# A two-layer network kernel on one core: first two stages joined with modulation in place later, and the grouped attention's projections as rounded products of 512 columns

## Chip, cores and metric

The kernel runs on one core of a Trainium2 chip, as one program. The metric is the device time of one launch in microseconds, the median of several runs. A core has a matrix engine (PE, TensorE), three elementwise engines (DVE or VectorE, ACT or ScalarE, POOL or GpSimd) and a queue engine (SP) that only issues DMA transfers here. Each engine works through its own list of instructions in order; they meet only through semaphores. Products go from SBUF into PSUM banks of 128 x 512 fp32 numbers.

## The reference

Two network blocks follow each other on a sequence of 2048 rows of 1024 features, all fp32.

```python
# block 1, once
mod = silu(c) @ w_ada + b_ada                   # 3 x 1024 numbers: shift, scale, gate
h = rms_norm(x, norm_pre) * (1 + scale) + shift
xa, ga, q, k, v, gb = split(h @ w_in)           # recurrence (xa, ga) and dilated attention
...
x = x + gate * rms_norm(concat(ya, yb) @ w_out, norm_post)

# block 2, two layers, latent rows (2048) and context rows (256) side by side
lat = (rms_norm(h, norm_g) * (1 + scale) + shift) @ w_in_2
cx  = the same for the context rows
# one of four branches is grouped attention: 4 query heads and 2 key/value heads of 64
ql = rope(rms_norm(q_l, q_g)); kl = rope(rms_norm(k_l, k_g)); vl = v_l
kc = rms_norm(k_c, k_g); vc = v_c               # context keys: no rotation
```

The outputs of both blocks must agree with fp32 arithmetic, so a product of rounded operands (type fp32r, one pass through PE) is made of three: high x high, high x low and low x high, where high is the rounded operand and low what rounding took away.

## The kernel before

One function writes one stage. In a stage each engine has its list, written out by hand; the stage ends with a barrier over all engines. Nothing reorders the lists.

**Start of block 1.** `stage_first` loads small vectors, makes tables of sines and cosines (DVE and ACT), a softplus polynomial (a chain of small DVE instructions), and the modulation: six groups of 512 columns of `w_ada`, each loaded as two halves (one issued by SP, one by ACT, `load_mod_groups`), each into its own slot (`slots`), multiplied by silu(c) on PE, groups 4 and 5 (the gate) first. Groups 0 to 3 become rows (ACT L323) that PE turns to columns (`turn`, L210); DVE ends the stage with `mods["one"]`, scale and shift per feature. Four of the slots lie in `hT`, so nothing can be written there before. At its end SP has issued loads of the first 8 of 16 tiles of x (ring of `XR` = 8 in `x_rows`).

`stage_norm` then takes the 16 tiles of x in four groups of four: ACT squares each tile with a running sum (L398), DVE makes the mean (L420), POOL the power -1/2 (L407), DVE scales the tile (L428), PE turns the group in 8 steps of four 128 x 128 transposes (L446) into two pairs of banks, and ACT and DVE copy even and odd steps from there into `hT`, multiplying by scale and adding shift on the way (L391, L416). The next two stages use the same function for block 2.

`stage_recurrent` begins with products of all of `hT` with the first weights (`project`, L510, four chunks of 512 rows each 8 x 128 deep), which ACT copies out (L557).

**Grouped attention, projections.** `stage_qkv2` runs once in each of the two layers of block 2. It works in units: first one unit for each 128-row tile with the 256 columns of q (4 heads; 18 tiles in layer 0, 16 in layer 1), then one for each of 18 tiles with the 256 columns of k and v. The weights of each are one group of 256 columns in a ring of two (`env.wring`, loaded by `load_groups`). A unit's product is 8 unrounded fp32 matmuls of 256 columns:

```python
for k in range(KT):
    mm = pe.matmul(ps[u % 4][:, 0:GC], hT[:, k, t * P:(t + 1) * P], w[:, k, :],
                   start=(k == 0), stop=(k == KT - 1))
```

The profile counts each such matmul as two instructions. After a unit ACT squares the heads (L2199), DVE sums by head (L2215) and makes the mean (L2217), POOL the power (L2280), DVE normalizes (L2242), applies the gain (L2250) and the four parts of the rotation (L2253 to L2257), POOL adds them (L2276) into the tile that SP stores (q) or PE turns (k, L2153). ACT then rounds the turned keys (L2186 to L2190) and DVE takes the low parts (L2225, L2226). DVE makes unit u + 1's mean ahead of unit u's normalization, and L2225 and L2226 come for the unit four back. `stage_attend` starts after the barrier.

The rounded products of the other stages (`Split`, L1549) split features in steps of 512 columns: ACT rounds (L1579), DVE subtracts (L1615), and a whole weight group is split once (ACT L1571, DVE L1606).

Of the kernel before, what the change touches and what calls it, by code (L numbers as in the profile page):

```python
# [9 lines left out]
ALU = mybir.AluOpType  # L10
# [113 lines left out]
def stage_first(env, slots, gate, x):  # L124
# [27 lines left out]
    order = (4, 5, 0, 1, 2, 3)  # L152
    with ExitStack() as ctx:
# [11 lines left out]
        levm = env.sb(ctx, "level_masks_in", [P, 2, 6, P // 2])  # L165
        ps = env.banks(ctx, "ps_vec", 1)[0]
        pm = env.banks(ctx, "ps_mod", MG)
        pt = env.banks(ctx, "ps_cols", 1)[0]
        ps2 = pm[3]
# [4 lines left out]
        @block.sync  # L174
        def _(sp):
            sp.dma_start(env.ident[:, :], A["k_ident"]).then_inc(cld.h, 16)
            for name, ap, n in rows:
                t, r = place[name]
                names = "abcd"[:len(ap.shape)]
                flat = ap if len(ap.shape) == 1 else ap.rearrange(f"{' '.join(names)} -> ({' '.join(names)})")  # L180
                sp.dma_start(vr[r:r + n, t, :], flat.rearrange("(r c) -> r c", c=P))\
                  .then_inc((cld if t == 0 and r < NCV else ld).h, 16)
            sp.dma_start(posi[:, :], A["positions"].rearrange("a (t p) -> (a t) p", p=P)).then_inc(ld.h, 16)
            for dst, src in consts:
                sp.dma_start(dst[(slice(None),) * len(dst.shape)], src).then_inc(ld.h, 16)
            load_mod_groups(env, sp, 0, slots, order)
            sp.dma_start(brow[:, :], A["b_ada"][:, 2 * D:].to_broadcast([P, D])).then_inc(bd.h, 16)
            sp.dma_start(mul[:, :], A["norm_post"].to_broadcast([P, D])).then_inc(bd.h, 16)
            for i in range(XR):
                sp.dma_start(x[:, i, :], A["x"][0, i * P:(i + 1) * P, :]).then_inc(env.sem(f"x_loaded{i}").h, 16)  # L190
            env.load_groups(sp, env.next_group + 2)
# [4 lines left out]
        def _(pe):  # L196
# [8 lines left out]
            pe.transpose(ps2[:, 0:NT], posf[:, :], env.ident[0:NT, 0:NT]).then_inc(tr.h, 1)  # L205
# [8 lines left out]
            for g in order:  # L214
                pe.wait_ge(env.sem(f"mod_w{g}").h, 32)
                if g == 3:
                    pe.wait_ge(pr.h, 1)
                for k in range(KT):
                    if g >= 4:
                        mm = pe.matmul(pm[g][:, :], env.csilu[:, k:k + 1].to_broadcast([P, P]), slots[g][:, k, :],  # L220
                                       start=(k == 0), stop=(k == KT - 1))
                    else:

                        for h in range(2):
                            mm = pe.matmul(pm[g][HD * h:HD * (h + 1), h * GC:(h + 1) * GC],
                                           env.csilu[:, k:k + 1].to_broadcast([P, HD]), slots[g][:, k, h * GC:(h + 1) * GC],
                                           start=(k == 0), stop=(k == KT - 1))
                mm.then_inc(mwu.h, 1)
                if 1 <= g <= 3:
                    turn(g - 1)  # L230
# [3 lines left out]
        def _(dve):  # L234
# [15 lines left out]
            dve.tensor_copy(pc[:, :], ps2[:, 0:NT]).then_inc(pr.h, 1)  # L250
# [13 lines left out]
            dve.tensor_scalar(t1[:, :, :], t1[:, :, :], -1.0, PI_F / 2, ALU.mult, ALU.add).then_inc(env.sem("angle_ready").h, 1)  # L264
            dve.wait_ge(env.sem("sines").h, 2)
# [4 lines left out]


# [15 lines left out]

            dve.wait_ge(bd.h, 32)
            for h in range(2):
                sl = slice(h * MC, (h + 1) * MC)  # L290
                dve.wait_ge(mwu.h, 1 + h)
                link(dve.tensor_tensor(gate[:, sl], pm[4 + h][:, :], brow[:, sl], ALU.add))
                link(dve.tensor_tensor(gate[:, sl], gate[:, sl], mul[:, sl], ALU.mult))
            dve.wait_ge(tn.h, 4)
# [7 lines left out]
        def _(act):  # L302
            load_mod_groups(env, act, 1, slots, order)
# [11 lines left out]
            act.activation(env.lb[:, 1, :, :], env.lb[:, 2, :, :], ACT.Sigmoid, scale=-1.0).then_inc(env.sem("lb_done").h, 1)  # L315
            act.wait_ge(env.sem("angle_ready").h, 1)
            act.activation(t1[:, :, :], t1[:, :, :], ACT.Sin).then_inc(env.sem("sines").h, 1)
            act.activation(ang[:, :, :], ang[:, :, :], ACT.Sin).then_inc(env.sem("sines").h, 1)
            for n, g in enumerate(order):
                if g < 4:  # L320
                    act.wait_ge(mwu.h, n + 1)
                    for h in range(2):
                        act.activation(row[0:1, g, h * GC:(h + 1) * GC],  # L323
                                       pm[g][HD * h:HD * h + 1, h * GC:(h + 1) * GC], ACT.Copy).then_inc(rc.h, 1)
        env.sem("act_chain").base += 1
    mwu.base, rc.base, bd.base, tn.base = MG, 8, 32, 4
    for g in range(MG):
        env.sem(f"mod_w{g}").base = 32
# [11 lines left out]


def load_mod_groups(env, eng, half, slots, order):

    ks = slice(half * KT // 2, (half + 1) * KT // 2)
    for g in order:
        eng.dma_start(slots[g][:, ks, :], env.A["w_ada"][0][:, g * MC:(g + 1) * MC].rearrange("(k p) c -> p k c", p=P)[:, ks, :])\
           .then_inc(env.sem(f"mod_w{g}").h, 16)
# [109 lines left out]
def stage_recurrent(env, hT, yaT, sumsq, ya_d):  # L457
# [6 lines left out]
    pm_x, pm_g = env.sem("xa_mm"), env.sem("ga_mm")  # L464
    ab, sd, rt, ix, yd, y2, ss = (env.sem(n) for n in ("decay_done", "decay_sq", "root_done", "gated_in", "ya_done",
                                                       "ya_squared", "ya_summed"))
    with ExitStack() as ctx:
# [83 lines left out]
        def _(act):  # L551
# [13 lines left out]

            for c in range(2):
                for q in range(NCH):
                    take_x(c, q)
            for c in range(CT):
# [36 lines left out]
        def _(dve):  # L606
            link = Link(dve, env.sem("dve_chain"))
            link(dve.memset(xp[:, 0:3], 0.0))
# [34 lines left out]
    for s_, c_ in ((xe, CT * NCH), (ge, CT * NCH), (pm_x, CT * NCH), (pm_g, CT * NCH), (cv, CT), (gm, 2 * CT * NCH),  # L643
# [1454 lines left out]
def stage_qkv2(env, layer, hT, q_d, room, spare, KA, KB, VN, qtiles):  # L2098
# [5 lines left out]

    units = [(0, t, 4) for t in range(qtiles)] + [(1, t, 2) for t in range(WT)]
    NU = len(units)
    NQ, NK = 3, 4
    mmd, nrm, rp, st = env.sem("proj_mm"), env.sem("qk_normed"), env.sem("rope_read"), env.sem("rope_sum")
# [4 lines left out]
    with ExitStack() as ctx:  # L2113
        ss = spare[:, 64 * NT:64 * NT + 12 * NU].rearrange("p (s u h) -> p s u h", s=3, h=4)
        hi = env.sb(ctx, "k_rounded", [P, 2, P], F32R)
        gn = room[:, 8 * CH:8 * CH + 2 * HD].rearrange("p (g e) -> p g e", g=2)
        s2 = env.sb(ctx, "qk_square", [P, 2, GC])
        take, at = {}, 0
        for name, n in (("nn", 2 * GC), ("ta", 2 * GC), ("tb", 2 * GC), ("qn", NQ * 2 * GC), ("nat", NK * GC)):
            take[name] = room[:, at:at + n]  # L2120
            at += n
        ring = lambda name, n: take[name].rearrange("p (r c) -> p r c", r=n)
        nn, ta, tb, qn, nat = ring("nn", 2), ring("ta", 2), ring("tb", 2), ring("qn", NQ), ring("nat", NK)
        cs = spare[:, 0:64 * NT].rearrange("p (i t e) -> p i t e", i=2, t=NT)
# [6 lines left out]
        def _(sp):  # L2131
# [1245 lines left out]
```

## Time and profile before

| what | value |
|---|---|
| median of 3 runs | 5102.38 us (5096.63 to 5104.45) |
| profiled execution: time, span | 5105.85 us, 5104.0 us |
| PE busy in the span | 4619.4 us (91%) |
| DVE, ACT, POOL busy | 2552.7, 1812.8, 1248.8 us |
| mean granted TensorE clock | 0.957 of full |
| first product of `stage_recurrent` | 105.84 us after the span's start |
| grouped projections, layer 0 | from 2079.27 us to 2217.5 us |
| grouped projections, layer 1 | from 3933.7 us to 4064.3 us |

The profiled execution took 1.85 us more than its span, and 3.5 us more than the median. "Granted clock" is the share of TensorE's full 2.4 GHz that the records show. In a timeline a line stands for one or several like instructions in a row (xN); the second number is how long they took, and brackets say how long the engine had stood before and what released it.

### The profile page before, as it was taken

Reading aid. Unit: us, or ns where it says so; the run is one execution under the profiler, and the core shown is the slowest. Engines: PE = TensorE matmul, PEld = TensorE weight load, DVE = VectorE, ACT = ScalarE, POOL = GpSimd, SP = SyncE. Lnnn points to the kernel's source line nnn. Section 1 sums busy time; section 2 is a strip of 40 time slices with the busy share of each in tenths; the row PEclk is TensorE's granted clock in tenths of the full one; section 3 lists DMA queues with packets and bytes.
Section 4 is the critical chain, followed back from the end, with each engine's and each line's share of the span. In section 5 each row is a group of like instructions: output and inputs, shape, how many; then the busy total and the mean of one; then the engine's idle time right before and its main releaser. Section 6 shows DMA issues by size and latency. Waiting matters only on the chain. (4 is left out here: it accounts for less than half of the span.)

```text
span 5104.0 us, 69099 instructions
## 1 busy us (share of the span) xinstructions
PE 4619.4 (91%) x26793; PEld 3262.8 (64%) x26793; DVE 2552.7 (50%) x5079; ACT 1812.8 (36%) x3472; POOL 1248.8 (24%) x1295
## 2 busy tenths in 40 slices
PE   6998998997969988999998998999898999989989
PEld 3447776775758656844556776877666745556767
DVE  3332245666644656445554474444655545533654
ACT  3332224663344111224444443243112224444431
POOL 1000022103410111418882000001222448850000
PEclk8999999998979999899999999999998999999999
DMA  5011103344420000100000202310000100002122
GB/s 198 8 41 71 61 1 129 135 154 163 154 95 26 1 10 1 59 15 11 11 11 29 74 29 87 91 38 17 1 10 20 48 9 11 11 14 71 44 83 91
DMA packets 150104, 272.24 MB, mean 53 GB/s; under 512 B 11756, under 2 KB 83092, under 8 KB 148116
## 3 DMA queue, kind: packets, MB, share of 16 engines
q1 hardware_dynamic: 145460, 257.34, 15.0%
q10 hardware_dynamic: 4320, 10.49, 0.6%
q8 instruction: 215, 3.52, 0.3%
q14 instruction: 109, 0.89, 0.1%
HBM read 198.50 MB, written 69.29 MB: 52 GB/s over the span
## 5 line engine op out<-in xcount | busy, mean ns | idle before, releaser
L1549 PE MATMUL ps_proj<-features_high,weights_high 128*128 128x512 f32 (+1 forms) x1168 | 470.9, 403 | 53.1 <-DVE features_low L1615 50.6
L1549 PE MATMUL ps_proj<-features_high,weight_ring_low 128*128 128x512 f32 (+1 forms) x1168 | 450.6, 386 | 0.0
L1549 PE MATMUL ps_proj<-features_low,weights_high 128*128 128x512 f32 (+1 forms) x1168 | 443.9, 380 | 0.0
L1615 DVE TENSOR_TENSOR features_low<-h_t,features_high 128x512 fp32r<-128x512 f32 (+2 forms) x300 | 224.3, 758 | 253.0 <-ACT features_high L1579 252.4
L1615 DVE TENSOR_TENSOR features_low<-features_or_outputs,features_high 128x512 fp32r<-128x512 f32 (+1 forms) x248 | 199.9, 816 | 228.0 <-ACT features_high L1579 227.5
L1549 PEld LDWEIGHTS ps_proj<-features_high,weights_high 128*128 128x128 f32 x1168 | 222.5, 190 | 120.9 <-issue 39.0
L1766 PE MATMUL ps_s<-qf,kb 64*128 64x128 f32 x3264 | 235.7, 285 | 60.8 <-DVE scores_t L1936 55.4
L1579 ACT ACTIVATE features_high<-h_t 128x512 fp32r<-128x512 f32 (+2 forms) x300 | 198.7, 665 | 257.8 <-PE ps_proj L1549 231.2
L2553 ACT ACTIVATE weight_ring<-ps_st 128x1024 f32<-128x1024 f32 x193 | 197.8, 1025 | 250.6 <-PE ps_st L2439 242.7
L1766 PEld LDWEIGHTS ps_s<-qf,kb 64*128 64x128 f32 x3264 | 200.8, 188 | 111.9 <-issue 59.2
L1579 ACT ACTIVATE features_high<-features_or_outputs 128x512 fp32r<-128x512 f32 (+1 forms) x248 | 176.3, 714 | 227.8 <-PE ps_proj L1549 202.4
L1549 PEld LDWEIGHTS ps_proj<-features_low,weights_high 128*128 128x128 f32 x1168 | 225.4, 193 | 46.0
L1549 PEld LDWEIGHTS ps_proj<-features_high,weight_ring_low 128*128 128x128 f32 x1168 | 222.6, 191 | 46.2 <-issue 7.7
L3050 PE MATMUL ps_o<-w_out_high,y_high 128*128 128x512 f32 x544 | 217.8, 400 | 30.1 <-DVE y_low L3068 21.7
L2601 DVE TENSOR_REDUCE features_or_outputs<-ps_max 128x2 f32<-128x1024 f32 x128 | 156.7, 1224 | 164.4 <-PE ps_max L2409 164.4
L2601 DVE TENSOR_REDUCE y_t<-ps_max 128x2 f32<-128x1024 f32 x128 | 156.7, 1224 | 153.4 <-PE ps_max L2409 153.4
L728 PE MATMUL ps_proj<-weights_high,features_high 128*128 128x512 f32 x512 | 207.4, 405 | 27.8 <-DVE features_low L823 27.8
L2583 POOL TENSOR_TENSOR features_or_outputs<-features_or_outputs,weight_ring 128x512 f32<-128x512 f32 x176 | 223.5, 1291 | 30.3 <-ACT weight_ring L2553 27.8
L2583 POOL TENSOR_TENSOR y_t<-y_t,weight_ring 128x512 f32<-128x512 f32 x176 | 223.4, 1291 | 28.8 <-ACT weight_ring L2553 26.4
L1162 ACT ACTIVATE scores<-scores,row_stats 128x256 f32<-128x256 f32 (+1 forms) x384 | 172.5, 451 | 119.2 <-DVE row_stats L1097 117.7
L3050 PE MATMUL ps_o<-w_out_low,y_high 128*128 128x512 f32 x544 | 214.5, 394 | 0.0
L3050 PE MATMUL ps_o<-w_out_high,y_low 128*128 128x512 f32 x544 | 214.3, 394 | 0.0
(440 smaller groups left out, 10230.7 us busy)
## 6 DMA issues: line engine op xcount, KB each, us to landing
weight_ring<-in_w_in_dram SPq DMA_DIRECT2D x40, 1024.0 KB, 5.9
weight_ring<-in_w_mod_dram SPq DMA_DIRECT2D x48, 512.0 KB, 4.2
x_res<-h_rows SPq DMA_DIRECT2D x32, 512.0 KB, 4.2
res<-result SPq DMA_DIRECT2D x48, 264.0 KB, 2.1
res_rows<-res SPq DMA_DIRECT2D x48, 264.0 KB, 3.9
h_t<-v_rows SPq DMA_DIRECT2D x3, 4096.0 KB, 13.8
q_rows<-q_rows SPq DMA_DIRECT2D x34, 256.0 KB, 2.6
x_rows<-in_x_dram SPq DMA_DIRECT2D x16, 512.0 KB, 9.5
```

The costliest lines, as they stand in the source:

```text
L728: mm = pe.matmul(out[:, :], f_[:, k, i * P:(i + 1) * P], w_[:, k0 + k, :], start=(k0 + k == 0 and n == 0), stop=(k0 + k == KT - 1 and n == 2))
L1162: act.activation(pr[:, u % 2, 2 * b + j, 0:w * P], sc[:, u % 2, 2 * b + j, 0:w * P], ACT.Exp, bias=stat[:, (u // 2) % 4, h:h + 1], scale=-1.0,
L1549: mm = pe.matmul(bank[:, 0:n], w_[:, k0 + k, i * P:(i + 1) * P], f_[:, k, 0:n], start=start, stop=stop)
L1579: act.activation(self.fh[:, s % NB, :, 0:n], self.hT[:, k0:k0 + KS, c0:c0 + n], ACT.Copy).then_inc(self.fhs.h, 1)
L1615: dve.tensor_tensor(self.fl[:, s % NB, :, 0:n], self.hT[:, k0:k0 + KS, c0:c0 + n], self.fh[:, s % NB, :, 0:n].bitcast(F32), ALU.subtract). ...
L1766: mm = pe.matmul(pS[pr][h][:, i * P:(i + 1) * P], kb[lo, s % 2, pr, i * P:(i + 1) * P], q, start=True, stop=True)
L2553: act.activation(pT[s % 3], sT[s % 2][:, :, :], ACT.Exp, scale=HD ** -0.5).then_inc(ex.h, 1)
L2583: pool.tensor_tensor(acc[g % 2][:, kv, :], before, pT[s % 3][:, kv, :], ALU.add).then_inc(pa.h, 1)
L2601: ins = dve.tensor_reduce(part[:, g % 2, t, c, :].rearrange("p (v i) -> p v i", v=2)[:, :, i], pM[:, :, 0:n], AXX, ALU.max)
L3050: mm = pe.matmul(ps[i % 2][half][:, :], y[:, i % 2, k, :], w[:, k, sl], start=(k == 0 and n == 0), stop=(k == KT - 1 and n == 2))
```

## The change

**Joined start.** `stage_first` now also does the work of `stage_norm` for block 1, which no longer runs there. All small loads go out on ACT's queue; SP's queue alternates groups of x tiles and the six weight groups, which now share three slots and two PSUM banks, and so wait for each other. PE's list alternates the modulation products with the groups of transposes. Turned tiles are copied to `hT` plainly, without scale and shift. `stage_recurrent` applies these in place: ACT modulates the even steps, DVE the odd ones, chunk by chunk, and PE's first products wait for each chunk.

**Grouped projections.** q, k and v of a tile are made as one product of 512 columns in rounded arithmetic. ACT rounds and DVE subtracts features in two steps a tile (`rounded`, `low_step`), and both weight groups at the start. DVE, ACT and POOL then treat the six heads of q and k at once. Layer 1 makes q for the two context tiles too and does not store it. The load of the second weight group is issued first on SP's queue, and both groups are released together at the end.

```diff
+def stage_first(env, slots, gate, x, hT):
...
+            def load_x(gi):
+                if gi >= 2:
+                    sp.wait_ge(tb.h, tb.at(8 * (gi - 1)))
...
+            def load_mod(n):
+                g = order[n]
+                if n >= 3:
+                    sp.wait_ge(mwu.h, n - 2)
...
+            load_x(0)
+            load_mod(0)
+            load_x(1)
+            load_mod(1)
+            load_mod(2)
+            load_x(2)
+            load_mod(3)
+            load_x(3)
+            load_mod(4)
+            load_mod(5)
             env.load_groups(sp, env.next_group + 2)
...
+            product(0)
+            turn_rows(0)
+            product(1)
+            turn_rows(1)
+            product(2)
+            product(3)
+            turn(0)
+            turn_rows(2)
+            turn_rows(3)
+            turn(1)
+            product(4)
+            turn(2)
+            product(5)
             turn(3)
...
+            copied(0)
+            normed(1)
+            copied(1)
             dve.wait_ge(bd.h, 32)
...
+            for gi in (2, 3):
+                normed(gi)
+                copied(gi)
...
+    md = [env.sem("modulated_act"), env.sem("modulated_dve")]
...
+                    if g == g0 and m == 0:
+                        for e in md:
+                            pe.wait_ge(e.h, e.at(4 * q + 4))
...
+            modulate(0)
+            modulate(1)
             for c in range(2):
                 for q in range(NCH):
                     take_x(c, q)
+                    if c == 0 and q + 2 < NCH:
+                        modulate(q + 2)
...
+def stage_qkv2(env, layer, hT, q_d, room, spare, KA, KB, VN, aT, qtiles):
...
+            for s in range(NS):
+                t, k0 = s // 2, KS * (s % 2)
+                if t == 0:
+                    pe.wait_ge(wls.h, wls.at(2 * (s + 1)))
+                if k0 == 0 and t >= 4:
+                    pe.wait_ge(nrm.h, nrm.at(t - 3))
+                pe.wait_ge(fls.h, fls.at(s + 1))
+                for k in range(KS):
+                    for n, f in enumerate((fh[:, s % 2, k, :], fh[:, s % 2, k, :], fl[s % 2][:, k, :])):
...
+                        if n == 1:
+                            for g in range(2):
+                                mm = pe.matmul(ps[t % 4][:, g * GC:(g + 1) * GC], f, env.wlow[:, (g0 + g) % 2, k0 + k, :],
+                                               start=False, stop=False)
+                        else:
+                            mm = pe.matmul(ps[t % 4][:, :], f, wh[:, k0 + k, :], start=start, stop=stop)
...
+            def low_step(s):
+                t, k0 = s // 2, KS * (s % 2)
+                dve.wait_ge(fhs.h, fhs.at(s + 1))
+                if s >= 2:
+                    dve.wait_ge(stp.h, stp.at(s - 1))
...
+            for t in range(WT):
+                if t + 1 < WT:
+                    low_step(2 * t + 2)
+                dve.wait_ge(sq.h, sq.at(t + 1))
+                link(dve.tensor_reduce(ss[:, 0, t, :], v3(s2), AXX, ALU.add))
+                dve.tensor_scalar(ss[:, 1, t, :], ss[:, 0, t, :], 1.0 / HD, EPS, ALU.mult, ALU.add).then_inc(mn.h, 1)
+                if t + 1 < WT:
+                    low_step(2 * t + 3)
+                dve.wait_ge(pw.h, pw.at(t + 1))
...
```

How the lists differ at two places. First ACT's list in the start of block 1 (`angle` and `rest` are the sine tables, `x_stat` the sums of squares, `mod_rows` the modulation rows). Before, from the sines to the last copy of `stage_norm`:

```order
L317 ACT_TABLE_LOAD
L317 ACTIVATE rest<-rest 128x512
L318 ACTIVATE angle<-angle 128x512
L323 ACTIVATE mod_rows<-ps_mod_39 1x256 x8
L153 UNCONDITIONAL_BRANCH
L384 UNCONDITIONAL_BRANCH
L398 ACTIVATE x_junk,x_stat<-x_rows 128x1024 x8
L391 ACTIVATE h_t<-ps_turn_a_43,mod_one 128x512 x4
L398 ACTIVATE x_junk,x_stat<-x_rows 128x1024 x4
```

ACT's list in the changed kernel, the same stretch in one stage:

```order
L405 ACTIVATE h_t,x_stat<-x_rows 128x2x512 x4
L422 ACT_TABLE_LOAD
L422 ACTIVATE rest<-rest 128x512
L423 ACTIVATE angle<-angle 128x512
L405 ACTIVATE h_t,x_stat<-x_rows 128x2x512 x4
L412 ACTIVATE h_t<-ps_turn_a_43 128x512 x8
L405 ACTIVATE h_t,x_stat<-x_rows 128x2x512 x4
L417 ACTIVATE mod_rows<-ps_mod_42 1x256 x4
L405 ACTIVATE h_t,x_stat<-x_rows 128x2x512 x4
L412 ACTIVATE h_t<-ps_turn_a_43 128x512 x8
L417 ACTIVATE mod_rows<-ps_mod_42 1x256 x4
```

The squares of x moved ahead of and between the sines and the modulation rows; the copies out of the banks of groups 2 and 3 now stand behind two modulation rows and the squares of group 3.

Second, DVE's list for one tile of the grouped projections in layer 0. Before, one q unit (a k unit has the same rows with half the columns, and L2225 and L2226 behind them):

```order
L2215 TENSOR_REDUCE features_or_outputs<-qk_square 128x4
L2217 TENSOR_SCALAR features_or_outputs<-features_or_outputs 128x4
L2242 TENSOR_TENSOR features_or_outputs<-ps_proj_153,features_or_outputs 128x256
L2250 TENSOR_TENSOR features_or_outputs<-features_or_outputs 128x256
L2253 TENSOR_TENSOR features_or_outputs<-features_or_outputs 128x128 x2
L2255 SCALAR_TENSOR_TENSOR features_or_outputs<-features_or_outputs 128x128
L2257 TENSOR_TENSOR features_or_outputs<-features_or_outputs 128x128
```

DVE's list in the changed kernel, one tile:

```order
L2367 TENSOR_TENSOR features_low<-h_t,features_high 128x512
L2392 TENSOR_REDUCE features_or_outputs<-features_or_outputs 128x6
L2393 TENSOR_SCALAR features_or_outputs<-features_or_outputs 128x6
L2367 TENSOR_TENSOR features_low_18721<-h_t,features_high 128x512
L2401 TENSOR_TENSOR features_or_outputs<-ps_proj_156,features_or_outputs 128x384
L2409 TENSOR_TENSOR features_or_outputs<-features_or_outputs 128x384
L2412 TENSOR_TENSOR features_or_outputs<-features_or_outputs 128x192 x2
L2414 SCALAR_TENSOR_TENSOR features_or_outputs<-features_or_outputs 128x192
L2416 TENSOR_TENSOR features_or_outputs<-features_or_outputs 128x192
L2373 TENSOR_TENSOR k_split<-ps_k_157,k_rounded 64x128
L2374 TENSOR_TENSOR k_split<-ps_k_157,k_high_ones 64x128
```

Two subtractions of features (L2367) are new in each tile, the first of them behind the rotation and key rows of the tile before; the mean of a tile now directly precedes its own normalization instead of standing one unit ahead.

## Rows read from the trace of the kernel before

**Rows 1.** Busy time by engine in two stretches, with granted clock and DMA
```profile
core 0: us, PE busy (x) PEld busy (x) DVE busy (x) ACT busy (x) POOL busy (x), PEclk, DMA share, GB/s
20.00:40.00 20.00, 16.47 (x42) 7.41 (x44) 11.18 (x43) 4.79 (x8) 0.00 (x0) 1.00 1.05 390
...
80.00:106.00 26.00, 14.94 (x81) 13.70 (x82) 14.34 (x24) 13.72 (x22) 4.94 (x7) 0.65 0.21 81
```

**Rows 2.** Timeline of the first two stages: start, duration, engine, instruction
```profile
23.53 15.47 PE L220 MATMUL ps_mod<-ya_t,c_silu 128*128 128x512 f32 x32 [4.52 <-DMA ya_t<-in_w_ada_dram]
...
25.29 0.63 ACT L317 ACTIVATE rest<-rest 128x512 f32<-128x512 f32 x1 [1.58 <-DVE rest L264]
...
33.60 0.17 DVE L286 TENSOR_SCALAR decay_scale<-softplus 128x4 f32<-128x4 f32 x1
...
46.32 3.67 PE L225 MATMUL ps_mod<-h_t,c_silu 128*64 128x256 f32 x32
...
55.98 0.17 DVE L297 SCALAR_TENSOR_TENSOR mod_one<-mod_tmp,vcols 128x8 f32<-128x8 f32 x1
...
58.08 0.55 POOL L407 TENSOR_TENSOR x_stat<-x_stat,minus_half 128x1 f32<-128x1 f32 x1 [57.65 <-DVE x_stat L420]
...
61.20 0.99 POOL L407 TENSOR_TENSOR x_stat<-x_stat,minus_half 128x1 f32<-128x1 f32 x1 [0.26 <-DVE x_stat L420]
...
105.84 55.17 PE L510 MATMUL ps_xa<-h_t,weight_ring 128*128 128x512 f32 x128 [1.17 <-PEq L366]
```

**Rows 3.** Groups by line in the start of block 1: busy, mean ns, idle before
```profile
L398 ACT ACTIVATE x_junk<-x_rows 128x1024 f32<-128x1024 f32 x16 | 16.8, 1050 | 12.1 <-DMA x_rows<-in_x_dram 10.0 <-PEq L153 1.9
```

**Rows 4.** Timeline at the ends of the grouped projections, layers 0 and 1
```profile
2079.29 31.01 PE L2165 MATMUL ps_proj<-weight_ring,h_t 128*128 128x256 f32 x130 [3.57 <-PEq L2002]
...
2085.74 0.38 ACT L2199 ACTIVATE qk_square<-ps_proj 128x256 f32<-128x256 f32 x1 [2.34 <-PE ps_proj L2165]
...
2206.58 3.62 PE L2165 MATMUL ps_proj<-weight_ring,h_t 128*128 128x256 f32 x16
...
2217.19 0.28 DVE L2226 TENSOR_TENSOR k_split<-ps_k,k_high_ones 64x128 fp32r<-64x128 f32 x1
...
3933.74 16.60 PE L2165 MATMUL ps_proj<-weight_ring,features_or_outputs 128*128 128x256 f32 x68 [3.33 <-PEq L2002]
...
4064.05 0.28 DVE L2226 TENSOR_TENSOR k_split<-ps_k,k_high_ones 64x128 fp32r<-64x128 f32 x1
```

**Rows 5.** Busy time in q units (first row) and k units (second), layer 0
```profile
2110.00:2140.00 30.00, 30.00 (x141) 26.41 (x140) 19.92 (x71) 3.37 (x9) 19.83 (x18) 1.00 0.21 80
2160.00:2200.00 40.00, 40.00 (x198) 34.97 (x197) 22.52 (x106) 16.06 (x64) 15.40 (x22) 1.00 0.01 1
```

**Rows 6.** Timeline of rounded products in block 2, 512 columns, then 256
```profile
1524.66 0.40 PE L1549 MATMUL ps_proj<-features_high,weights_high 128*128 128x512 f32 x1
...
1528.82 0.28 PE L1549 MATMUL ps_proj<-features_high,weights_high 128*128 128x256 f32 x1
...
1534.41 0.28 PE L1549 MATMUL ps_proj<-features_low,weights_high 128*128 128x256 f32 x1
```

**Rows 7.** Groups by line and shape: busy, mean ns of one
```profile
L1615 DVE TENSOR_TENSOR features_low<-h_t,features_high 128x512 fp32r<-128x512 f32 x204 | 144.0, 717 | 157.5 <-ACT features_high L1579 157.0
...
L1579 ACT ACTIVATE features_high<-h_t 128x512 fp32r<-128x512 f32 x204 | 128.3, 631 | 167.2 <-PE ps_proj L1549 160.3 <-PE ps_proj L1551 6.2
...
L1606 DVE TENSOR_TENSOR weight_ring_low<-weight_ring,weights_high 128x1024 fp32r<-128x1024 f32 x36 | 42.4, 1220 | 6.6 <-ACT weights_high L1571 6.6
...
L2280 POOL TENSOR_TENSOR features_or_outputs<-features_or_outputs,minus_half 128x4 f32<-128x4 f32 x18 | 18.2, 1014 | 17.7 <-DVE features_or_outputs L2217 17.7
...
L2280 POOL TENSOR_TENSOR features_or_outputs<-features_or_outputs,minus_half 128x2 f32<-128x2 f32 x18 | 12.6, 703 | 29.7 <-DVE features_or_outputs L2217 29.7
```

**Rows 8.** DMA issues of the page: count, KB each, us from issue to landing
```profile
weight_ring<-in_w_in_dram SPq DMA_DIRECT2D x40, 1024.0 KB, 5.9
...
x_rows<-in_x_dram SPq DMA_DIRECT2D x16, 512.0 KB, 9.5
```

**Rows 9.** PE in a stretch of rounded products with stops: busy, granted clock
```profile
3078.00:3118.00 40.00, 36.25 (x169) 1.00 0.00 1
```

More of the change, by code:

```diff
@@ L318, in _ @@
             act.activation(ang[:, :, :], ang[:, :, :], ACT.Sin).then_inc(env.sem("sines").h, 1)
[L319 to L324, printed above, removed]
+            squares(1)
+            copied(0)
+            copied(1)
+            squares(2)
+            mod_row(2)
+            mod_row(3)
+            squares(3)
+            copied(2)
+            copied(3)
+            mod_row(4)
+            mod_row(5)
+        @block.gpsimd
+        def _(pool):
+            for i in range(NT):
+                pool.wait_ge(ms.h, ms.at(i + 1))
+                pool.tensor_tensor(st[:, 2, i:i + 1], st[:, 1, i:i + 1], env.mhalf[:, :], ALU.pow).then_inc(rs.h, 1)
         env.sem("act_chain").base += 1
     mwu.base, rc.base, bd.base, tn.base = MG, 8, 32, 4
+    gx.base = 2
+    for i in range(XR):
+        xl[i].base += 16 * len(range(i, NT, XR))
+    for s_, c_ in ((sq, NT), (ms, NT), (rs, NT), (xn, NT), (tb, 2 * NT), (ec[0], NT), (ec[1], NT)):
+        s_.base += c_
     for g in range(MG):
@@ L564, in take_g, with modulate @@
                 act.activation(gs[:, c % 2, q * CH:(q + 1) * CH], psg[n % 2][:, :], ACT.Silu).then_inc(ge.h, 1)
+            def modulate(q):
+                for k in range(0, KT, 2):
+                    h = hT[:, k, q * CH:(q + 1) * CH]
+                    act.activation(h, h, ACT.Identity, bias=mod[:, 0, 1, k:k + 1], scale=mod[:, 0, 0, k:k + 1]).then_inc(md[0].h, 1)
+            modulate(0)
+            modulate(1)
             for c in range(2):
@@ L607, in _ @@
             link = Link(dve, env.sem("dve_chain"))
+            for q in range(NCH):
+                for k in range(1, KT, 2):
+                    h = hT[:, k, q * CH:(q + 1) * CH]
+                    dve.tensor_scalar(h, h, mod[:, 0, 0, k:k + 1], mod[:, 0, 1, k:k + 1], ALU.mult, ALU.add).then_inc(md[1].h, 1)
             link(dve.memset(xp[:, 0:3], 0.0))
@@ L2176, in _, with rounded @@
+            for t in range(WT - 2, WT):
+                turn(t)
         @block.scalar
         def _(act):
-            def high(u):
-                g, t, nh = units[u]
-                if g == 0:
-                    return
+            def rounded(s):
+                t, k0 = s // 2, KS * (s % 2)
+                if s >= 2:
+                    act.wait_ge(stp.h, stp.at(s - 1))
+                act.activation(fh[:, s % 2, :, :], hT[:, k0:k0 + KS, t * P:(t + 1) * P], ACT.Copy).then_inc(fhs.h, 1)
@@ L2190, in high @@
                 act.activation(KA[HD:P, 1, ts], pt[t % NK][HD:P, P:2 * P], ACT.Copy).then_inc(kh.h, 1)
+            rounded(0)
+            for half in range(2):
+                ks = slice(half * KS, (half + 1) * KS)
+                for g in range(2):
+                    w = env.group_here(act, g0 + g)
+                    act.activation(wh[:, ks, g * GC:(g + 1) * GC], w[:, ks, :], ACT.Copy).then_inc(whs.h, 1)
+            rounded(1)
             one = env.ones[HD:HD + 1, None, :].to_broadcast([1, WT, P])
@@ L2262, in _ @@
+            for t in range(WT - 3, WT):
+                low(t)
             link.close()
```

345 lines of the change are left out of this document (193 added, 152 removed).

## The prediction

> **What bounds it now.** I read the share of busy time first: PE works 4619.4 of 5104.0 us, so what counts is work taken from PE, and the places where PE stands. The change touches three places, which I read in the timeline, in windows and in the groups by line.
>
> At the start, PE's first product with `hT` runs at 105.84 [rows 2]. From 20 to 40 us the loads come at 390 GB/s and PE is busy with them; from 80 to 106 PE has the turns of two x groups at a granted clock of 0.65 and is busy 14.94 of 26 us [rows 1]. So the first stage waits for loads, the second for squares, powers and turns, and they stand one behind the other.
>
> In the grouped projections PE never stops: 30.00 of 30 and 40.00 of 40 us, with DVE at 19.92 and 22.52 [rows 5]. 141 instructions of 16 a unit are 8.81 q units, 3.41 us each; 198 of 18 are 11.0 k units, 3.64 each with two transposes (0.23). PE bounds both stages.
>
> **The joined start.** I follow the new order from what bounds each step.
> - DVE's chain of angles ends as before, where ACT's sines could begin at 25.3 [rows 2]. Then DVE normalizes group 0. Four powers come at up to 0.99 each [rows 2] with some 0.45 around them, 4.4 us, to 29.7. Tables and softplus follow, 7.3 as before (26.5 to 33.8 [rows 2]), to 37.0; the copies of group 0's turns end at 39.4.
> - PE's second product, half of 15.47 less what the cold first one took, 6.9, to 46.4; turns of group 1, 3.7, to 50.1; DVE's gate 1.3, to 51.4; products 2 and 3 at 3.67 each [rows 2], to 58.8. Their loads are just hidden: those of x group 2 are issued at 39.4 and land within 9.5 [rows 8], the 2.1 MB of the fourth weight group add 5.4 at 390 GB/s, so 54.4.
> - A modulation row on ACT (0.8), then squares of group 3, 4 x 1.05 [rows 3], stand ahead of ACT's copies of group 2: 63.8. The rest of its turns 5.2, DVE's normalization of group 3 4.4, to 73.4. Two groups of turns took 14.94 on PE with the clock at 0.65 [rows 1], 7.5 each; I take 6.9 for the last, since the products before leave the clock higher: 80.3.
> - Product 4, row and turn, product 5, and the tail: 3.67 + 1.1 + 3.67, and 2.5 from the last product to `mods` (the one of before begins at 46.32 + 3.67 = 50.0, ends 53.7, and DVE ends at 56.15 [rows 2]): 91.2. Barrier 0.5.
> - Modulation of the first chunk, four steps of 512 columns at 0.63 [rows 7], 2.5: 94.2. The other chunks lie under the products.
>
> PE has done little just ahead, so the first products start slowly. The first unit of layer 0 shows the price: from 2079.29 to its square at 2085.74 it takes 6.45 in place of 3.41 [rows 4], 3.0 lost. Before, the last turns ran ahead of it without a break, and the first 128 products took 55.17, 0.43 each [rows 2], at full clock. So 97.2 stands against 105.84: **-8.6**. The bounds are 0 (the shared slots take it all) and -26 (everything follows the loads: 25 MB at 390 GB/s are 65, and the 10 to 15 of the tail).
>
> **A tile of the grouped projections.** PE: a rounded product of 512 columns takes 4.16/18 = 0.231 (18 from 1524.66 to 1528.82), one of 256 5.59/47 = 0.119 [rows 6]. A tile has 8 x (2 x 0.231 + 2 x 0.119) = 5.61, with two transposes 5.84, against 3.41 + 3.64 = 7.05 for its two units now.
>
> DVE becomes a second pace. A q unit costs it 19.92/8.81 = 2.26, a k unit 22.52/11 = 2.05 [rows 5], of which 0.57 are the two key rows (0.28 each [rows 4]). The four heads and the two give (2.26 - 1.48)/2 = 0.39 a head and 0.70 fixed, so six heads take 3.04. With 0.57 and two subtractions of 0.717 [rows 7] DVE has 5.0 of busy time, under PE's 5.84. But it now waits for POOL's power inside each tile, where a mean used to stand one unit ahead. The power takes 0.703 for 2 columns and 1.014 for 4 [rows 7], so 1.32 for 6 (estimated), plus 0.3 of hand-offs; one subtraction covers 0.7, and 0.9 stays open: 5.9.
>
> These two hold each other. From one sum on DVE a whole pass (5.9) leads to the features of the tile after next; their product (5.6) and its square and hand-offs (0.7) lead to the sum two tiles on. (5.9 + 5.6 + 0.75)/2 = 6.13, and I take **6.15 a tile**. Bounds: 5.84 (PE alone) and 6.6 (the power covered by nothing). ACT has two roundings of 0.63 [rows 7] and some 2.1 of squares, values and keys, POOL some 3.3, both hidden.
>
> **The ends of these stages.** Rounding the weights is new ahead of the first product. The second weight group is issued as the stage starts and lands 5.9 later [rows 8], ACT's rounding of its half (up to 1.2) and DVE's subtraction 1.22 [rows 7] follow: PE starts 8.3 after the stage. The first tile takes 5.6 + 3.0 (cold, as above). So it ends 16.9 after the start, and 17 periods follow, the last two without rotation on DVE at PE's 5.85: 15 x 6.15 + 2 x 5.85 = 104.0. Behind the last product come square, sum, power, rotation, turn and key rows, 7.3 before (2210.2 to 2217.47 [rows 4]), and 8.7 with six heads in one chain.
> - Layer 0: 2079.3 + 16.9 + 104.0 + 8.7 = 2208.9 against 2217.5: **-8.6**.
> - Layer 1 had 34 units, not 36, and now makes q for the context tiles too, so it gains less: 3933.7 + 16.9 + 104.0 + 7.7 = 4062.3 against 4064.3 [rows 4]: **-2.0**.
>
> The load of the first weight group of the next stage comes later than before, as both groups are released together; the attention between them runs hundreds of us and covers it. Without that cover it would cost its 5.9.
>
> **Sum.** -8.6 - 8.6 - 2.0 = -19.2. The profiled execution took 5105.85, so 5086.6; it stood 3.5 above the median, so **5083 us**.
>
> The Trainium skill, "TensorE: Matmul & The Clock Gate", section "Back-to-back issue gap", gives columns over 2.4 GHz plus about 2.5 ns, 216 and 109 ns here, where the rows have 231 and 119. By the page a tile is 5.2 on PE and the sum some 8 us lower; I go by the rows, which are this kernel's own products.
>
> **Rivals.**
> 1. *PE alone paces the tiles.* If the power hides, 5.84 holds: some 30 tiles x 0.31 = 9.5 less, **5073**. For it: DVE's 5.0 of work fits. Against it: the wait for the power has no second unit to stand behind. 0.2.
> 2. *The joined start gives nothing.* Three slots and a ring of 8 chain loads to products and turns; PE's list is strict, so one late load of x group 2 or 3 moves all behind it. The price is the 8.6: **5092**. 0.13.
> 3. *POOL's power and DVE's subtraction slow each other.* The power of one column took 0.55 alone and 0.99 beside DVE's scaling [rows 2]. In a tile it would now run beside a subtraction of two SBUF operands; x 1.8 adds 0.53 to 1.06 a tile, 18 us at 0.53 for 34 tiles: **5101**, no change. Against it: 0.703 and 1.014 [rows 7] lie on one line with 0.55, though DVE's two-operand work ran beside them. 0.08. The Trainium skill, "GPSIMD Engine Reference", section "1. Specifications", states this: POOL shares its SBUF interfaces with VectorE, in contention with its two-port modes and with two SBUF inputs. By that rule rival 3 holds.
> 4. *The clock falls in the tiles (the slower side).* PE now stops some 0.3 in each. If the granted clock goes to the 1.2 GHz level, a tile costs 5.6 more. From 3.4 of the 36 tiles the gain is gone, from 5.2 the kernel is slower by 0.2%; a quarter, nine tiles, costs 50: **5133**. Against it: rounded products with stops, busy 36.25 of 40, kept clock 1.00 [rows 9]. For it: the turns at the start, with longer stops, ran at 0.65 [rows 1]. 0.05. The Trainium skill's TensorE page, "A second HAM failure mode: psum-queue depth-cycling", tells of such a fall with frequent small stops; by that rule rival 4 holds, and rows 9 speak against it.
>
> **Chances.** The forecast 0.54, the rivals 0.2, 0.13, 0.08 and 0.05. A change of 0.2%, 10.2 us, is about the least that a measurement of this kernel tells from none: 5092.2 and 5112.6 are the limits. The forecast's own range is 5074 to 5093 (tiles between 5.9 and 6.4, the start by 5 either way). Rival 1 is inside at its lower end, rival 2 at its upper. For eight in ten I go to 5066 (start nearer to its loads) and 5100. Faster: forecast and rival 1 nearly whole, half of rival 2, 0.77. Same: the other half, rival 3 and a little of the forecast, 0.17. Slower: 0.06.
>
> **What the profile would show.** Right: PE's first product with `hT` near 94; a tile every 6.15 us, with PE's stops ended by DVE's low features, POOL's power of six columns near 1.3 and DVE idle behind it; PE standing about 8.3 at the start of both grouped stages, which last about 130 and 129 us. Wrong: PE without stops in the tiles (rival 1), first product past 100 with PE waiting for x or a weight group (rival 2), powers of 1.8 or more (rival 3), a granted clock below 1 between 2100 and 2200 (rival 4). A rounding by ACT that comes late behind the keys, or a slower product than 0.231, would break the forecast in a way that no rival covers.

## The result, and the profile after

The changed kernel took 5117.95 us (median of 10 runs, 5109.73 to 5122.62), the kernel before 5104.51 beside it (10 runs). The ratio is 1.0026, 95% interval 1.0017 to 1.0034: slower by 0.26%, where 5083 was forecast, with a range of 5066 to 5100.

| what, us | before | after |
|---|---|---|
| span of the profiled execution | 5104.0 | 5118.1 |
| PE busy | 4619.4 | 4591.9 |
| first product with `hT` | 105.84 | 96.72 |
| grouped projections, layer 0 | 138.2 | 142.9 |
| grouped projections, layer 1 | 130.6 | 143.3 |

PE has less to do and the start is shorter, but the two grouped stages are 17.4 us longer together. First the timeline of PE at the start, after the change; it answers to [rows 2]:

```profile
76.36 1.12 PE L258 MATMUL ps_turn_a<-ident,x_rows 128*128 128x128 f32 x4 [5.10 <-DVE x_rows L320]
...
92.15 0.41 PE L227 MATMUL ps_cols<-ident,mod_rows 1*128 1x1 f32 x4 [0.87 <-ACT mod_rows L417]
...
96.72 57.67 PE L628 MATMUL ps_xa<-h_t,weight_ring 128*128 128x512 f32 x128 [4.17 <-DVE h_t L738]
```

The first product comes 9.1 us earlier, and the same 128 products take 57.67 in place of 55.17. That is the slow start of PE after a stretch with little work, 2.5 us: from 90 to 97 PE worked 1.96 of 7 us, and from 96.72 to 102 the granted clock is 0.52, about the 1.2 GHz level; before, PE had worked 7.69 of the 9.84 us ahead of these products, and they began at 1.00. So 6.6 of gain are left.

Next the busy times in a stretch of layer 0, which answers to [rows 5]:

```profile
core 0: us, PE busy (x) PEld busy (x) DVE busy (x) ACT busy (x) POOL busy (x), PEclk, DMA share, GB/s
2110.00:2140.00 30.00, 25.59 (x146) 21.58 (x145) 22.86 (x50) 11.86 (x34) 17.58 (x14) 1.00 0.10 36
```

PE was busy all of the time before; now it stands 4.4 of 30 us. The granted clock is 1.00. The timeline of one tile on DVE and POOL shows who makes it wait:

```profile
2122.39 0.67 DVE L2367 TENSOR_TENSOR features_low<-h_t,features_high 128x512 fp32r<-128x512 f32 x1
...
2123.21 0.47 PE L2304 MATMUL ps_proj<-weights_high,features_high 128*128 128x512 f32 x1 [1.10 <-DVE features_low L2367]
...
2123.64 0.69 DVE L2367 TENSOR_TENSOR features_low<-h_t,features_high 128x512 fp32r<-128x512 f32 x1
...
2123.82 1.70 POOL L2442 TENSOR_TENSOR features_or_outputs<-features_or_outputs,minus_half 128x6 f32<-128x6 f32 x1 [3.10 <-DVE features_or_outputs L2393]
...
2125.55 0.56 DVE L2401 TENSOR_TENSOR features_or_outputs<-ps_proj,features_or_outputs 128x384 f32<-128x384 f32 x1 [1.21 <-POOL features_or_outputs L2442]
...
2126.14 0.56 DVE L2409 TENSOR_TENSOR features_or_outputs<-features_or_outputs 128x384 f32<-128x384 f32 x1
...
2126.74 1.60 DVE L2412 TENSOR_TENSOR features_or_outputs<-features_or_outputs 128x192 f32<-128x192 f32 x2
...
2128.26 0.35 DVE L2414 SCALAR_TENSOR_TENSOR features_or_outputs<-features_or_outputs 128x192 f32<-128x192 f32 x1
...
2129.53 0.67 DVE L2367 TENSOR_TENSOR features_low<-h_t,features_high 128x512 fp32r<-128x512 f32 x1
```

From one first subtraction to the next are 7.14 us (2122.39 to 2129.53); 6.15 was forecast. DVE has no gap but the 1.21 in which it waits for the power: DVE's pass sets the tile, and PE waits 1.10 for it. Two rows are too long: the power (1.70, not 1.32) and the rotation's two products of 192 columns (1.60), though the two rotation instructions behind them, of the same 192 columns, take 0.35 each. Narrow windows of the same tile part the pair and POOL's two additions:

```profile
2126.19 1.66 POOL L2438 TENSOR_TENSOR features_or_outputs<-features_or_outputs 128x512 f32<-128x512 f32 x1
...
2126.74 1.33 DVE L2412 TENSOR_TENSOR features_or_outputs<-features_or_outputs 128x192 f32<-128x192 f32 x1
```

The addition for q, of the tile before, begins at 2126.19 beside DVE's gain (L2409), which runs until about 2126.7. It takes 1.66, where it took 1.27 before; 2126.7 + 1.27 is 2127.97, about its end at 2127.85. The first rotation product begins at 2126.74 and ends at 2128.07, that is 0.2 after the addition. So they seem to stand behind each other and not beside. The same kernel has both rows without the neighbour: in the first tile no addition is due, and in the last tile no subtraction. Timeline of those two:

```profile
2093.25 0.63 DVE L2412 TENSOR_TENSOR features_or_outputs<-features_or_outputs 128x192 f32<-128x192 f32 x2
...
2208.99 1.32 POOL L2442 TENSOR_TENSOR features_or_outputs<-features_or_outputs,minus_half 128x6 f32<-128x6 f32 x1 [2.58 <-DVE features_or_outputs L2393]
```

The pair takes 0.63 there and the power 1.32, the value read off the line through 0.703 and 1.014 [rows 7]. Last the ends of the stage in layer 0:

```profile
2074.12 0.37 SPq L98 DMA_DIRECT2D weight_ring<-in_w_in_dram  x1
...
2079.11 2.95 ACT L2338 ACTIVATE weights_high<-weight_ring 128x1024 fp32r<-128x1024 f32 x3 [3.38 <-DMA weight_ring<-in_w_in_dram]
...
2081.48 0.80 PE L2304 MATMUL ps_proj<-weights_high,features_high 128*128 128x512 f32 x1 [10.87 <-DVE weight_ring_low L2383]
...
2216.75 0.28 DVE L2374 TENSOR_TENSOR k_split<-ps_k,k_high_ones 64x128 fp32r<-64x128 f32 x1
```

PE starts 7.4 after the stage (8.3 forecast); ACT waits 3.38 of it for the second weight group. The stage lasts from 2074.1 to 2217.0. In layer 1 the same two ends are at 3927.1 and 4070.4:

```profile
3927.09 0.37 SPq L98 DMA_DIRECT2D weight_ring<-in_w_in_dram  x1
...
4070.14 0.28 DVE L2374 TENSOR_TENSOR k_split<-ps_k,k_high_ones 64x128 fp32r<-64x128 f32 x1
```

### The profile page after: what moved, and what is told of

Same layout as the page of the kernel before. It is cut to its first block and busy times, and to the rows that moved or that the text cites. A ratio compares the mean times of both kernels' runs of the same rounds, so it can differ in the third digit from the quotient of the medians.

```text
span 5118.1 us, 68980 instructions
## 1 busy us (share of the span) xinstructions
PE 4591.9 (90%) x26825; PEld 3232.2 (63%) x26825; DVE 2612.3 (51%) x4909; ACT 1863.8 (36%) x3534; POOL 1262.1 (25%) x1263
```

## Experiments

**Theory:** a DVE instruction with two operands in SBUF and a POOL instruction that reads SBUF go one after the other. The new order puts POOL's addition beside the rotation and its power beside a subtraction. **Rivals:** the forms for six heads are simply that long; or the loss lies in the joined start.

**1. The joined start alone**, with the grouped projections of before. The whole function `stage_qkv2` is that of before; its call is shown:

```diff
-            stage_qkv2(env, layer, hT, q_d, room, spare, KA, KB, VN, a_at, qtiles)
+            stage_qkv2(env, layer, hT, q_d, room, spare, KA, KB, VN, qtiles)
```

> The joined start with the grouped projections of before. By the profile after, the first product with hT came 9.1 us earlier (96.7 against 105.8) and the stage gave back 2.5 of it in a slow start, so the gain should be about 6.6 us: 5098 against 5104.5, ratio 0.9987. If the joined start gives the gain back in later stages (rival: the loss of the change lies here), ratio 1.000 or above.

Measured 5092.94 against 5106.59, ratio 0.9976 (0.9965 to 0.9987), 12 us less (7 to 18). The forecast's 8.6 lie in it; the start is not where the loss is. In the trace of this run the first product comes at 97.10 and the 128 products take 57.69, so the start itself gives 6.2; what the rest of the 12 is, no run shows.

**2. The grouped projections alone**, with the start of before (the same exchange the other way).

> The new grouped projections with the start of before. If they hold the whole loss: the two stages together 17.4 us longer (142.9 + 143.3 against 138.2 + 130.6), 5122, ratio 1.0034. If they were as forecast (10.6 us shorter) and the loss lay elsewhere: 5094, ratio 0.998.

Measured 5122.84 against 5106.59, ratio 1.0030 (1.0020 to 1.0041), 15 us more (10 to 21). They hold the loss, and more than all of it; in the trace the two stages last 140.9 and 143.6. The two halves, -12 and +15, add up to +3, where the whole change measured +13 (9 to 17). That is about as far as the three intervals let them lie apart, and no run explains it; so what follows rests on durations inside the stages more than on times of a few us.

**3. POOL's additions ahead of its power.** Both stand in POOL's list; the additions now run while POOL waited for the mean:

```diff
+                if t >= 1:
+                    add(t - 1)
                 pool.wait_ge(mn.h, mn.at(t + 1))
                 pool.tensor_tensor(ss[:, 2, t, :], ss[:, 1, t, :], env.mhalf[:, :].to_broadcast([P, NH]), ALU.pow).then_inc(pw.h, 1)
-                if t >= 1:
-                    add(t - 1)
```

> The change, with POOL's additions of a tile put before its power of the next tile, into the time in which POOL stood. Theory (an instruction of DVE with two operands in SBUF and one of POOL that reads SBUF go one after the other, whichever came first): the rotation's two products of 192 columns fall from 1.60 to about 0.7 us together, since no addition runs beside them; the additions now meet the subtractions, which wait up to 0.7, and the power ends later, so a tile goes from 7.14 to 6.6 to 7.1 and the time to 5105 to 5117. Rival (the six-head forms are simply that long on DVE): the pair stays at 1.6 and the time at 5118.

Measured 5108.61, ratio to before 0.9997 (0.9987 to 1.0008): 9 less than the change by medians, 15 by the two ratios to the kernel before. The timeline of a tile:

```profile
2109.95 1.74 POOL L2438 TENSOR_TENSOR features_or_outputs<-features_or_outputs 128x512 f32<-128x512 f32 x1
...
2110.46 0.54 DVE L2392 TENSOR_REDUCE features_or_outputs<-features_or_outputs 128x6 f32<-128x384 f32 x1
...
2111.04 0.68 DVE L2393 TENSOR_SCALAR features_or_outputs<-features_or_outputs 128x6 f32<-128x6 f32 x1
...
2114.71 0.63 DVE L2412 TENSOR_TENSOR features_or_outputs<-features_or_outputs 128x192 f32<-128x192 f32 x2
```

The rotation's pair is 0.63 with the same shapes, so the forms are not long by themselves. The wait went elsewhere: the mean, six columns and 0.17 before, now takes 0.68 and ends with the addition (2109.95 + 1.74 = 2111.69). The sum beside it, a reduction of one operand, keeps its 0.54. A tile is 6.75 (first subtractions at 2116.54 and 2123.29 in the same timeline): 7.14 - 0.97 + 0.51, and 0.07 in the first subtraction.

**4. No addition for q.** It is cut to 8 results, so q is left mostly unwritten:

```diff
+                    if g == 0:
+                        pool.tensor_tensor(dst[:, 0:8], ta[:, t % 2, 0:8], tb[:, t % 2, 0:8], ALU.add).then_inc(st.h, 1)
+                        continue
```

> The change with POOL's addition for the four q heads cut from 512 results to 8, so q is left mostly unwritten. Theory (instructions that share the port go one after the other): nothing of length stands beside the rotation; its pair of products falls from 1.60 to 0.63 us, a tile from 7.14 to 6.2, and the time by 2 x 15 x 0.95 and some 2 for the ends, to 5088. That is the 6.15 a tile of the forecast. Rival (the additions of POOL are not the cause): tile 7.14 and 5118.

Measured 5094.17 against 5107.97, ratio 0.9972 (0.9959 to 0.9985). The power and the pair in the timeline of a tile:

```profile
2121.24 1.72 POOL L2445 TENSOR_TENSOR features_or_outputs<-features_or_outputs,minus_half 128x6 f32<-128x6 f32 x1 [3.26 <-DVE features_or_outputs L2393]
...
2124.18 0.63 DVE L2412 TENSOR_TENSOR features_or_outputs<-features_or_outputs 128x192 f32<-128x192 f32 x2
```

The pair is 0.63, as expected. The time is 6 above what I expected: a tile is 6.4 (6.2 and 6.6 in turn), 0.75 less than in the change and not 0.95. With the addition gone the two loops of the prediction hold each other: in every second tile DVE's sum stands 0.3 for ACT's square of PE's product. And the power still takes 1.7.

**5. The power alone.** Both subtractions stand ahead of the sum, and the two key rows, which read PSUM, behind the mean:

```diff
                     low_step(2 * t + 2)
+                    low_step(2 * t + 3)
...
-                if t + 1 < WT:
-                    low_step(2 * t + 3)
+                if t >= 3:
+                    low(t - 3)
                 dve.wait_ge(pw.h, pw.at(t + 1))
```

> The change with both subtractions of a tile ahead of the sum, and the two key rows between the mean and the wait for the power, so that no instruction with two SBUF operands runs beside POOL's power. Theory: the power takes 1.32 as it does in the last tile, in place of 1.69; the rotation's pair stays at 1.6; DVE's pass is 6.9 and the time about 5112. Rival (a power of six columns takes 1.69 by itself): 1.69 stays.

The timeline of a tile:

```profile
2126.63 0.29 DVE L2373 TENSOR_TENSOR k_split<-ps_k,k_rounded 64x128 fp32r<-64x128 f32 x1
...
2126.68 1.32 POOL L2441 TENSOR_TENSOR features_or_outputs<-features_or_outputs,minus_half 128x6 f32<-128x6 f32 x1 [3.34 <-DVE features_or_outputs L2394]
...
2129.22 1.60 DVE L2413 TENSOR_TENSOR features_or_outputs<-features_or_outputs 128x192 f32<-128x192 f32 x2
...
2131.57 0.69 DVE L2367 TENSOR_TENSOR features_low<-h_t,features_high 128x512 fp32r<-128x512 f32 x1 [0.21 <-DVE features_or_outputs L2417]
...
2132.49 0.69 DVE L2367 TENSOR_TENSOR features_low<-h_t,features_high 128x512 fp32r<-128x512 f32 x1 [0.22 <-ACT features_high L2320]
```

The power falls to 1.32 beside key rows that read PSUM, and the pair stays at 1.60, both as expected. The time was 5119.92 and not 5112 (ratio 1.0024, 1.0012 to 1.0036), for a tile is still 7.1: the 0.38 went into two new stops. The first subtraction stands 0.21 behind the rotation, where the key rows lay between them in the change, and in every second tile the second one waits 0.2 to 0.3 for ACT's rounding. So this run shows what makes the power long, but not a gain from a shorter one.

**6. The addition in pieces of one head**, four instructions in place of one:

```diff
-                for g, dst, h0, nh in ((1, nat[:, t % NK, :], 4, 2), (0, qn[:, t % NQ, :], 0, 4)):
+                for g, dst, h0, nh in ((1, nat[:, t % NK, :], 4, 2), *((0, qn[:, t % NQ, h * P:(h + 1) * P], h, 1) for h in range(4))):
...
```

> The change with POOL's addition for q in four instructions of one head each (128 results, 0.46 each by the line through 0.73 for 256 and 1.27 for 512). Theory: the first rotation product waits for one piece and not for the whole addition, so it falls from 1.33 to about 0.7; then DVE and the pieces take turns, so the four rotation instructions together end between 1.5 (DVE goes first) and 3.2 us (strict turns) where they took 2.15. Rival (both engines share a bandwidth and run together, slower): the first product stays near 1.3 and the four near 2.15, since POOL moves the same bytes.

The timeline of DVE's rotation in a tile:

```profile
2125.36 1.04 DVE L2412 TENSOR_TENSOR features_or_outputs<-features_or_outputs 128x192 f32<-128x192 f32 x2
2126.32 0.61 DVE L2414 SCALAR_TENSOR_TENSOR features_or_outputs<-features_or_outputs 128x192 f32<-128x192 f32 x1
2126.85 0.61 DVE L2416 TENSOR_TENSOR features_or_outputs<-features_or_outputs 128x192 f32<-128x192 f32 x1
```

The group of POOL's pieces in layer 0, by line and shape (busy, mean ns of one, idle before):

```profile
L2438 POOL TENSOR_TENSOR features_or_outputs<-features_or_outputs 128x128 f32<-128x128 f32 x72 | 42.5, 619 | 0.0
```

The wait is spread evenly. The first product no longer waits for a whole addition (1.04 for the pair), but the next two rotation instructions, 0.35 each in the change, take 0.61, and a piece 0.62 on POOL. That fits turns, in which one waits for the other's whole instruction, now a short one. Two engines that run beside each other at half speed would look the same here; against that speaks the change itself, where one product takes 1.33 and the two instructions behind the pair 0.35 each, and the mean of experiment 3. The four end 2.10 after the first began, as in the change (2.14), a tile is 7.12, and the time is 5117.83, ratio 1.0016 (1.0006 to 1.0027), not to be told from the change. Shorter pieces alone buy nothing, as the turns add up to the same.

**7. Normalization one tile later.** DVE does sum, mean and both subtractions of tile t, then normalization and rotation of tile t - 1; PE turns keys one tile later:

```diff
+            def normalized(t):
                 dve.wait_ge(pw.h, pw.at(t + 1))
...
+                if t >= 1:
+                    normalized(t - 1)
...
-                if s % 2 and t >= 2:
-                    turn(t - 2)
+                if s % 2 and t >= 3:
+                    turn(t - 3)
...
```

> The change, with each tile's normalization and rotation on DVE one tile later, behind the sum, mean and both subtractions of the next (and the turns on PE one tile later). DVE no longer waits for POOL's power. Theory: the 1.2 us of DVE's wait go from each tile, and the additions fall on the subtractions and sums of the next tile, where at most one of them (0.7 to 1.3) is waited for: 5.9 to 6.3 a tile against 7.14, 2 x 15 x 1.0 = about 30 us less, 5088 (5080 to 5095). Rival (forms simply longer): DVE's own work of 6.1 a tile sets 6.2, the pair of rotation products still at 1.6 wherever POOL is; 5092.

Measured 5081.31 against 5106.59, ratio 0.9942 (0.9926 to 0.9958). Busy times of a stretch of layer 0 (columns as in the same view above):

```profile
2110.00:2140.00 30.00, 30.00 (x177) 25.97 (x176) 24.93 (x64) 15.09 (x41) 21.19 (x16) 1.00 0.12 45
```

The timeline of a tile:

```profile
2114.48 1.73 POOL L2447 TENSOR_TENSOR features_or_outputs<-features_or_outputs,minus_half 128x6 f32<-128x6 f32 x1 [0.44 <-DVE features_or_outputs L2417]
...
2115.52 0.56 DVE L2402 TENSOR_TENSOR features_or_outputs<-features_or_outputs 128x384 f32<-128x384 f32 x1
2116.11 0.63 DVE L2405 TENSOR_TENSOR features_or_outputs<-features_or_outputs 128x192 f32<-128x192 f32 x2
...
2117.41 2.44 POOL L2443 TENSOR_TENSOR features_or_outputs<-features_or_outputs 128x256 f32<-128x256 f32 x2 [1.21 <-DVEq L2410]
2117.42 0.29 DVE L2373 TENSOR_TENSOR k_split<-ps_k,k_rounded 64x128 fp32r<-64x128 f32 x1
...
2117.94 0.77 DVE L2367 TENSOR_TENSOR features_low<-h_t,features_high 128x512 fp32r<-128x512 f32 x1
...
2120.29 1.72 POOL L2447 TENSOR_TENSOR features_or_outputs<-features_or_outputs,minus_half 128x6 f32<-128x6 f32 x1 [0.44 <-DVE features_or_outputs L2417]
```

PE is busy all 30 us again, and a tile is 5.81 (2114.48 to 2120.29), PE's own 5.84 of the forecast. The power is no shorter (1.73), but nothing waits for it. The additions start behind the rotation, beside key rows, and meet the next tile's first subtraction, which takes 0.77. I had expected 5088 (5080 to 5095).

**8. The same as 7, with the second weight group a stage earlier** (only what it adds to 7 is shown):

```diff
 def stage_hgrn_norm(env, layer, oT, zT, chunks):
...
+        @block.sync
+        def _(sp):
+            env.load_groups(sp, env.next_group + 2)
```

> The kernel with normalization one tile later, and the load of the second weight group issued one stage earlier. At the start of the grouped stages ACT waited 3.4 and 3.5 us for that load. If that wait is all that holds PE there: 6.9 less than with normalization one tile later, 5074. If PE's start is set by the roundings and subtractions instead, or the load gets in the way of the stage before: 5079 to 5082.

The timeline of the stage's start in layer 0:

```profile
2071.32 0.34 SPq L2272 DMA_DIRECT2D features_or_outputs<-in_k_axial_dram  x1
...
2071.89 3.88 ACT L2342 ACTIVATE weights_high<-weight_ring 128x1024 fp32r<-128x1024 f32 x4
...
2075.37 0.79 PE L2308 MATMUL ps_proj<-weights_high,features_high 128*128 128x512 f32 x1 [7.57 <-DVE weight_ring_low L2387]
```

ACT rounds all four parts without a wait, and PE starts 4.1 after the stage (2071.3) in place of 7.4. Measured 5072.10 against 5107.97, ratio 0.9927 (0.9913 to 0.9941): the fastest version by its median, 0.7% under the kernel before. Its interval overlaps that of experiment 7; by the traces PE starts 3.3 earlier in layer 0, where ACT had waited 3.38.

## Why the prediction was wrong, point by point

**The step that failed** is the cost of a tile on DVE and POOL, "5.9" for DVE's pass and "6.15 a tile", which took durations from rows in which neither engine had to wait for the other. Measured: 7.14. The rotation's pair waits 0.97 for POOL's addition of the tile before (experiments 3 and 4), and the power 0.38 for the subtraction that was to cover it (5), so that DVE stands 1.21 for the power where 0.9 was taken. 5.9 + 0.97 + 0.38 = 7.25, about the 7.14. Over the 15 periods of each layer 0.99 each are 29.7, about the 28.0 by which the two stages came out longer than forecast (142.9 + 143.3 against 129.6 + 128.6). The spans forecast (-19.2) and found (+14.1) are 33.3 apart: 28.0 in these stages, 2.0 at the start, and 3.3 from stretches with the same code, in which two executions differ by more than that (behind layer 1's stage 1039.7 before and 1047.7 after).

Why the rows of before hid it: there POOL's addition ran while DVE waited for the next square. Timeline of a q unit before:

```profile
2119.66 1.27 POOL L2276 TENSOR_TENSOR features_or_outputs<-features_or_outputs 128x512 f32<-128x512 f32 x1 [0.71 <-DVE features_or_outputs L2257]
2120.69 0.42 DVE L2215 TENSOR_REDUCE features_or_outputs<-qk_square 128x4 f32<-128x256 f32 x1 [1.10 <-ACT qk_square L2199]
...
2121.14 0.17 DVE L2217 TENSOR_SCALAR features_or_outputs<-features_or_outputs 128x4 f32<-128x4 f32 x1
2121.22 0.42 DVE L2242 TENSOR_TENSOR features_or_outputs<-ps_proj,features_or_outputs 128x256 f32<-128x256 f32 x1
2121.39 1.01 POOL L2280 TENSOR_TENSOR features_or_outputs<-features_or_outputs,minus_half 128x4 f32<-128x4 f32 x1 [0.46 <-DVE features_or_outputs L2217]
2121.68 0.42 DVE L2250 TENSOR_TENSOR features_or_outputs<-features_or_outputs 128x256 f32<-128x256 f32 x1
```

DVE was free for 1.10, then came a reduction, and the mean behind it began at 2121.14, when the addition had ended (2120.93). The slack that the change took from DVE was what kept the two apart.

**Rival 3** had the mechanism and a chance of 0.08, with a price of 0.53 a tile from the power alone. That 0.53 is half of the 1.06 which its factor of 1.8 gives for 1.32, and no row has the half; 0.38 was measured. It missed the addition behind the power, which costs more, and its sign, powers of 1.8 or more, did not come (1.70). It was set low because powers of 2 and 4 columns lay on one line; they did so as nothing with two SBUF operands was running when they began (L2242, which reads PSUM, in the rows above). [rows 2] had it, with this row of the same timeline:

```profile
61.03 0.74 DVE L428 TENSOR_SCALAR x_rows<-x_rows,x_stat 128x1024 f32<-128x1024 f32 x1
```

The power that takes 0.99 begins at 61.20, inside this scaling, which ends at 61.77: 0.99 is 0.55 and a wait of 0.44, about the scaling's rest. The Trainium skill, "SBUF — State Buffer", sections "SBUF: two separate sides" and "Who interferes with whom", says that DVE and GpSimd share a port pair as an exclusive lock, that whichever starts first keeps it for the whole instruction, and that DVE takes part with two SBUF inputs or in a two-port mode. Experiments 3 to 6 agree: 0.97, 0.51 and 0.38 are each the rest of the other's instruction. By that page the addition should have been laid beside each DVE row of the tile.

**Rival 1** (PE paces) was wrong for the change and holds in experiment 7, at 5.81. **Rival 2** is wrong: the start gave 6.6 in the trace and 12 (7 to 18) timed in experiment 1, 8.6 forecast; its first product came at 96.7 where 94.2 was summed, and the slow start cost 2.5 where 3.0 was taken. **Rival 4** is wrong: the granted clock was 1.00 although PE stood 4.4 of 30 us.

**Sizes that held:** PE's 5.84 a tile (5.81; its product terms add up to 5.60, not 5.61), the power's 1.32 when nothing is beside it, PE's start in the stage (7.4, with 8.3 forecast). The end behind the last tile was 9.4 (2207.6 to 2217.0) where 8.7 was taken.

## What to carry to other kernels

Before costs are summed engine by engine, lay POOL's list beside DVE's at the new order and mark each pair of a POOL instruction and a DVE instruction with two SBUF operands (or a scaling in SBUF): count them one after the other. A power of few columns counts so only at its beginning. When this stage, which PE alone had bound, got more work on DVE, the idle time that had kept DVE and POOL apart was the first to go. The step that waited for POOL was better moved one tile later than covered: by the two ratios to the kernel before that gave 0.8% here, and PE paces the tiles again.

## What the runs showed of the hardware that was not expected

- Even a DVE instruction of six columns waits for the rest of a POOL addition of 512: the mean 0.68 in place of 0.17 (experiment 3). A reduction (0.54) and instructions with one operand in PSUM (L2401 0.56, the key rows 0.29) did not wait beside additions.
- A power on POOL waits at its beginning (1.70 in place of 1.32), but it doesn't hold DVE up: in experiment 7 the gain with two SBUF operands took its 0.56 from 2115.52, inside the power from 2114.48 to 2116.21, and before the change L2250 took its 0.42 inside a power of four columns. So such a power doesn't keep DVE out to its end, unlike the "whole instruction" of the Trainium skill's "SBUF — State Buffer", "SBUF: two separate sides".
- Four additions of 128 columns in turns with DVE took 0.62 each on POOL, and the whole rotation no longer than with one addition of 512.
